# Triangular inversion up to blocks of 32 on side-by-side diagonal blocks, in a DeltaNet, SSD and expert-mixer layer

## The diff under test

Up to level 4 only the four diagonal blocks of 32x32 of a matrix are kept. They lie side by side, a [128, 32] strip for each head, in the tile `xx`, with X and XT next to each other (a = 0 and 1). The products of the first step and of levels 1 to 4 become one 32x32x32 product for each diagonal block and head, and the first step makes the transposed start on TensorE as well. VectorE's mask takes 128x128 elements a group in place of 128x512; X and XT are added in one step of 128x256 in place of two of 128x512. After level 4 VectorE spreads the strips over whole matrices: XT into [128, 512] and, in the tiles of 128 rows, X into [64, 256] (two steps a group), and a new semaphore `whole` tells TensorE and ScalarE that this is done. Level 5 now reads 32-row operands where it read 64 rows, and joins X only in the first 64 rows; level 6 makes the same products. The mask table shrinks to fit.

```diff
+BLK = 1 << BLOCKED
+NMASK = (2 + BLOCKED) * BLK + P
+
+
+def diagonal(rows):
+
+    return [slice(r, min(r + BLK, rows)) for r in range(0, rows, BLK)]
...
-                if l < levels - 1:
+                if BLOCKED <= l < levels - 1:
...
+        boxes = diagonal(R)
+        flat = lambda n: B[n].rearrange("p s i n -> p (s i n)")
+        half = 2 * SUB * HD
+        xx = flat("X")[:, half:2 * half].rearrange("p (s a i n) -> p s a i n", s=2, a=2, i=SUB)
+        X64 = flat("X")[0:HD, 0:half].rearrange("p (s i n) -> p s i n", s=2, i=SUB)
+        t32 = flat("T1")[:, 0:2 * SUB * BLK].rearrange("p (s i n) -> p s i n", s=2, i=SUB)
+        T64 = flat("T1")[:, half:2 * half].rearrange("p (s i n) -> p s i n", s=2, i=SUB)
...
-                            last = mm(bank[b][0:R, i * P:i * P + R], atp[0:R, s, i, 0, 0:R], ident[0:R, 0:R], start=True, stop=True)
+                            for d in boxes:
+                                mm(bank[b][d, i * BLK:(i + 1) * BLK], atp[d, s, i, 0, d], ident[d, d.start:d.start + BLK],
+                                   start=True, stop=True, skip_group_check=True)
+                        for i in range(SUB):
+                            for d in boxes:
+                                n, at_ = d.stop - d.start, P + i * BLK
+                                last = mm(bank[b][d, at_:at_ + n], ident[d, d], atp[d, s, i, 0, d],
+                                          start=True, stop=True, skip_group_check=True)
+                                if n < BLK:
+                                    last = mm(bank[b][d, at_ + n:at_ + BLK], ident[d, d], ident[d, 0:BLK - n],
+                                              start=True, stop=True, skip_group_check=True)
...
                                 if l == 1:
                                     pe.wait_ge(S["inverse"], 2 * hf + s + 1)
                                 else:
+                                    U.taken(pe, "XT", hf, s, l - 1)
+                                if l > BLOCKED:
                                     U.taken(pe, "X", hf, s, l - 1)
-                                    U.taken(pe, "XT", hf, s, l - 1)
                                 b = U.open(pe, "T", hf, s, l)
-                                for i in range(SUB if l >= BLOCKED else 0):
-                                    for low, high in squares(l):
-                                        last = mm(bank[b][low, i * P + high.start:i * P + high.stop], atp[high, s, i, 0, low],
-                                                  X[high, s, i, high], start=True, stop=True, skip_group_check=True)
-                                for i in range(SUB if l < BLOCKED else 0):
-                                    last = mm(bank[b][0:R, i * P:i * P + R], atp[0:R, s, i, 0, 0:R], X[0:R, s, i, 0:R], start=True, stop=True)
+                                for i in range(SUB):
+                                    if l < BLOCKED:
+                                        for d in boxes:
+                                            last = mm(bank[b][d, i * BLK:(i + 1) * BLK], atp[d, s, i, 0, d], xx[d, s, 0, i, :],
+                                                      start=True, stop=True, skip_group_check=True)
+                                    elif l == BLOCKED:
+                                        for low, high in squares(l):
+                                            last = mm(bank[b][low, i * BLK:(i + 1) * BLK], atp[high, s, i, 0, low], xx[high, s, 0, i, :],
+                                                      start=True, stop=True, skip_group_check=True)
+                                    else:
+                                        last = mm(bank[b][HD:P, i * HD:(i + 1) * HD], atp[0:HD, s, i, 0, HD:P], X64[:, s, i, :],
+                                                  start=True, stop=True, skip_group_check=True)
                                 U.filled(last, "T", hf, s, l)
...
                                 U.taken(pe, "T", hf, s, l)
-                                if l < levels - 1:
+                                if BLOCKED <= l < levels - 1:
                                     b = U.open(pe, "X", hf, s, l)
-                                    for i in range(SUB if l >= BLOCKED else 0):
-                                        for low, high in squares(l):
-                                            whole = slice(low.start // HD * HD, low.start // HD * HD + HD)
-                                            last = mm(bank[b][low, i * P + high.start:i * P + high.stop], XT[whole, s, i, low],
-                                                      T1[whole, s, i, high], start=True, stop=True, skip_group_check=True)
-                                    for i in range(SUB if l < BLOCKED else 0):
-                                        last = mm(bank[b][0:R, i * P:i * P + R], XT[0:R, s, i, 0:R], T1[0:R, s, i, 0:R], start=True, stop=True)
+                                    for i in range(SUB):
+                                        last = mm(bank[b][BLK:HD, i * BLK:(i + 1) * BLK], xx[BLK:HD, s, 1, i, :], t32[BLK:HD, s, i, :],
+                                                  start=True, stop=True, skip_group_check=True)
                                     U.filled(last, "X", hf, s, l)
                                 b = U.open(pe, "XT", hf, s, l)
-                                for i in range(SUB if l >= BLOCKED else 0):
-                                    for low, high in squares(l):
-                                        whole = slice(low.start // HD * HD, low.start // HD * HD + HD)
-                                        last = mm(bank[b][high, i * P + low.start:i * P + low.stop], T1[whole, s, i, high],
-                                                  XT[whole, s, i, low], start=True, stop=True, skip_group_check=True)
-                                for i in range(SUB if l < BLOCKED else 0):
-                                    last = mm(bank[b][0:R, i * P:i * P + R], T1[0:R, s, i, 0:R], XT[0:R, s, i, 0:R], start=True, stop=True)
+                                for i in range(SUB):
+                                    if l < BLOCKED:
+                                        for d in boxes:
+                                            n = d.stop - d.start
+                                            if l < levels - 1:
+                                                mm(bank[b][d, i * BLK:(i + 1) * BLK], xx[d, s, 1, i, 0:n], t32[d, s, i, :],
+                                                   start=True, stop=True, skip_group_check=True)
+                                        for d in boxes:
+                                            n = d.stop - d.start
+                                            last = mm(bank[b][d, P + i * BLK:P + (i + 1) * BLK], t32[d, s, i, 0:n], xx[d, s, 1, i, :],
+                                                      start=True, stop=True, skip_group_check=True)
+                                    elif l == BLOCKED:
+                                        for low, high in squares(l):
+                                            last = mm(bank[b][high, i * BLK:(i + 1) * BLK], t32[low, s, i, :], xx[low, s, 1, i, :],
+                                                      start=True, stop=True, skip_group_check=True)
+                                    else:
+                                        last = mm(bank[b][0:HD, i * HD:(i + 1) * HD], T64[HD:P, s, i, :], XT[HD:P, s, i, HD:P],
+                                                  start=True, stop=True, skip_group_check=True)
...
+                    pe.wait_ge(S["whole"], 2 * hf + 2)
...
+                                act.wait_ge(S["whole"], 2 * hf + s + 1)
                                 if l < levels - 1:
                                     b = U.ready(act, "X", hf, s, l)
+                                    U.read(cp(X64[BLK:HD, s, :, 0:BLK], per4(b)[BLK:HD, 0].rearrange("p (i n) -> p i n", i=SUB)), "X", hf, s, l)
+                                b = U.ready(act, "XT", hf, s, l)
+                                if l == BLOCKED:
                                     for low, high in squares(l):
-                                        last = cp(B["X"][low, s, :, high], per4(b)[low, :, high])
-                                    U.read(last, "X", hf, s, l)
-                                b = U.ready(act, "XT", hf, s, l)
-                                for low, high in squares(l):
-                                    last = cp(B["XT"][high, s, :, low], per4(b)[high, :, low])
+                                        last = cp(XT[high, s, :, low], per4(b)[high, 0].rearrange("p (i n) -> p i n", i=SUB))
+                                else:
+                                    last = cp(XT[0:HD, s, :, HD:P], bank[b][0:HD, 0:SUB * HD].rearrange("p (i n) -> p i n", i=SUB))
...
-                mask = lambda l: bc_mid(masks[0:R, l, 0:R], SUB)
-                heads4 = lambda b: bank[b][0:R, :].rearrange("p (h n) -> p h n", h=SUB)[:, :, 0:R]
```

(59 more changed lines are left out.)

## What the kernel has to compute

```python
# per head and chunk: g = log decay, beta = write strength
cum = jnp.cumsum(gc, axis=-1)
decay = jnp.exp(jnp.where(causal, cum[..., :, None] - cum[..., None, :], -jnp.inf))
kk = jnp.einsum('bhid,bhjd->bhij', kc, kc)
a_mat = jnp.where(strict, bc[..., :, None] * kk * decay, 0.0)
rhs = jnp.concatenate([bc[..., None] * vc, (bc * jnp.exp(cum))[..., None] * kc], axis=-1)
sol = lax.linalg.triangular_solve(a_mat + eye, rhs, left_side=True, lower=True, unit_diagonal=True)
...
# the rest of the layer: x -> LN -> one projection -> [gated DeltaNet (above) | Mamba-2 SSD] -> one projection -> LN
# then the expert mixer, per token: top 16 of 128*128 experts in each of 8 heads
act = jax.nn.gelu(jnp.einsum('thkd,td->thk', u_tab[idx], xb).astype(jnp.float32), approximate=False)
return jnp.einsum('thk,thkd->td', (gate * act).astype(xb.dtype), v_tab[idx])
```

## Baseline

| | value |
|---|---|
| Time, median of three | 5006.22 us |
| Profiled execution, its own time | 5011.02 us |
| Its span | 5009.2 us |
| Granted TensorE clock, mean | 0.806 |
| TensorE busy | 3401.7 us (68%) |
| VectorE busy | 3190.9 us (64%) |
| GpSimd busy | 2651.6 us (53%) |
| ScalarE busy | 723.7 us (14%) |
| HBM traffic over the span | 302 GB/s |

### Its profile

How to read it: one execution, slowest core, us unless ns; L and a number is a source line. 1 busy time by engine, 2 the same in 40 slices (tenths; PEclk the granted TensorE clock), 3 DMA queues, 4 the chain that set the end, 5 groups by cost and what they waited for, 6 DMA issues and landing times. The chain is left out here.

```text
span 5009.2 us, 53151 instructions
## 1 busy us (share of the span) xinstructions
PE 3401.7 (68%) x17745; PEld 1949.0 (39%) x17745; DVE 3190.9 (64%) x7030; ACT 723.7 (14%) x2596; POOL 2651.6 (53%) x2240
## 2 busy tenths in 40 slices
PE   7978377598887576565589988756656564565516
PEld 6665362254462362253144446235225312321101
DVE  5335896588544896688568744389667855664370
ACT  2131110021210210210022121021020101000000
POOL 1000376455525575676545543557568657736565
PEclk9988668699989678777789998877877776677658
DMA  5453578899849789999979884978999998879897
GB/s 187 143 194 118 180 259 325 310 346 343 343 150 367 286 302 372 363 331 360 365 275 340 298 302 164 363 282 304 370 367 317 358 346 297 302 305 357 307 374 286
DMA packets 460477, 1497.55 MB, mean 299 GB/s; under 512 B 53184, under 2 KB 115456, under 8 KB 447632
## 3 DMA queue, kind: packets, MB, share of 16 engines
q0 software_dynamic: 317952, 1141.01, 62.5%
q1 hardware_dynamic: 121040, 330.55, 17.7%
q10 hardware_dynamic: 21216, 22.60, 1.4%
HBM read 1455.22 MB, written 55.52 MB: 302 GB/s over the span
## 5 line engine op out<-in xcount | busy, mean ns | idle before, releaser
L2169 POOL DMA_INDIRECT e_ring<-peer_u,e_idx x1024 | 1330.4, 1299 | 881.7 <-issue 412.1
L2169 POOL DMA_INDIRECT e_ring<-peer_v,e_idxT x1024 | 1115.6, 1089 | 926.9 <-PE e_ff L2340 491.6
L2225 DVE CUSTOM_DVE_ANT_0 e_ring<-e_ring,e_x 128x1024 f32<-128x1024 f32 x1024 | 1222.7, 1232 | 246.6 <-DMA e_ring<-peer_u,e_idx 231.6
L2340 PE MATMUL e_ff<-e_ring,e_strips 128*32 128x512 f32 x4096 | 676.2, 793 | 547.4 <-DMA e_ring<-peer_v,e_idxT 451.3
L363 PE MATMUL p_ps<-p_hT,p_w 128*128 128x256 f32 (+2 forms) x1728 | 570.4, 485 | 0.0
L2340 PEld LDWEIGHTS e_ff<-e_ring,e_strips 128*32 128x32 f32 x4096 | 148.0, 130 | 965.7 <-issue 963.5
L363 PEld LDWEIGHTS p_ps<-p_hT,p_w 128*128 128x128 f32 x1728 | 328.8, 195 | 207.4 <-issue 127.9
L387 PE MATMUL p_ps<-p_w,p_hT 128*128 128x512 f32 (+1 forms) x576 | 251.9, 600 | 0.0
L1322 PE MATMUL bank<-X,atp 128*128 128x128 f32 (+1 forms) x1120 | 170.7, 305 | 93.6 <-DVE XT L1764 57.8
L1941 DVE MAX8 top<-kb_kdec 128x8 f32<-128x128 f32 (+1 forms) x144 | 40.3, 280 | 300.3 <-ACT kb_kdec L1672 277.9
L1336 PE MATMUL bank<-T,XT 128*128 128x128 f32 (+1 forms) x1088 | 167.3, 304 | 91.4 <-DVE T L1772 91.4
(11 more groups left out here) (392 smaller groups left out, 5106.4 us busy)
## 6 DMA issues: line engine op xcount, KB each, us to landing
p_w<-w_in SPq DMA_DIRECT2D x156, 512.0 KB, 3.6
wbuf<-wc SPq DMA_DIRECT2D x56, 1024.0 KB
wbuf<-w_out SPq DMA_DIRECT2D x40, 1024.0 KB
e_ring<-peer_v,e_idxT POOLq DMA_INDIRECT x1104
atp<-w_out SPq DMA_DIRECT2D x16, 1024.0 KB
kb_kdec<-w_out SPq DMA_DIRECT2D x16, 1024.0 KB, 13.6
atp<-wc SPq DMA_DIRECT2D x16, 1024.0 KB
e_ring<-peer_u,e_idx POOLq DMA_INDIRECT x1024
```

What stands on the lines that cost most here:

```text
L2169: g.indirect_dma_start(out=self.ring[:, plan.slot(i), :], out_offset=None, in_=table[:, :], in_offset=at, bounds_check=NEXP - 1, oob_is_er ...
L2225: v.tensor_tensor_reduce(out=self.ring[0:U, i, :], in0=self.ring[0:U, i, :], in1=self.x[0:U, :], scale=1.0, scalar=0.0, op0=ALU.mult, op1= ...
L2340: last = nc.tensor.matmul(self.ff[i][32 * j:32 * j + 32, :], self.strips[:, p.strip_of[t] % NSTRIP, j, 31 - s:63 - s], self.ring[:, self.s ...
```

## Expected

TensorE and VectorE hand work to each other in the inversion; VectorE limits where dot products lie between, gathers nearly in the fifth tile. Savings of 84, 72, 12 and 12 us make 180, less 15 for the clock: 4840 us, range 4765 to 4920.

## Measured

Run time went up by 2.6%.

The changed kernel takes 5143.82 us (median of nine runs, 5135.87 to 5158.27) beside 5018.64 us for the kernel before (median of ten, 4997.93 to 5028.1). The ratio is 1.0259, with a 95% interval of 1.0241 to 1.0277: 125 us slower, where 166 us faster was forecast, and outside the range.

A forecast was written before the change was run, and what follows sets the result against it.

The forecast's parts named there:

- VectorE loses 14 us in each half: VectorE's work in the inversion, per half of a tile, was to fall from 22 us to about 8 us.
- TensorE does the small products in 10 us a half, 15 us less than before: In a half's inversion, 448 small products at 0.69 us for 32 were to replace 25 us of large ones.
- The halves without much else between lose 14 us: Six halves of the first, third and sixth tiles were to lose about 14 us each, 84 us together.
- The halves where VectorE is the limit lose 12 us: Six halves of the second, fourth and seventh tiles, gathers having room, were to lose about 12 us each, 72 us.
- The fifth and eighth tiles lose 3 us a half: Their four halves, which wait for gathers, were to lose 3 us each, 12 us together.
- The two halves of the packed tile: With shorter steps and three levels, the packed tile was to lose 12 us in all.
- A lower clock costs 15 us: 15 us taken off the saving, since shorter, sparser products may lower the granted clock and slow what stands beside them.
- The way to a slower kernel that was named: Small products don't overlap, cost 0.1 us each, 45 us in place of 25; ends near 5100 us; slower given 0.03.
- the halves' savings were taken to reach the end whole: The savings of all the tiles' halves were summed to 180 us and taken off the kernel's time, less 15 us.

## Afterwards

### Why the prediction was wrong

**The main cause.** Cutting the products of the first step and of levels 1 to 4 into 32x32x32 pieces gave TensorE more than four times as many of them, 896 records in a half of a tile in place of 208, and here TensorE did not run them without pausing. In the changed kernel it stands idle 262 us in the middle of these products, where no engine made it wait; in the kernel before 26 us. With one product of 128 columns in place of four of 32 (the same columns, waits and VectorE steps, a quarter of the small products, with one head's blocks given to four), 181 us of this idle time and 142 us of TensorE's busy time went, and the kernel went from 5144 to 4953 us: 1.2% under the 5008 us of the kernel before beside it.

**VectorE loses 14 us in each half: right.** In the second half of the fourth tile its busy time fell from 55.75 to 41.07 us, 14.7 us. But work saved on VectorE saves time only while VectorE is the limit. TensorE's gaps took over: the stretch went from 56.6 to 62.3 us, with VectorE waiting up to 9.1 us at a time.

**TensorE does the small products in 10 us a half, 15 us less than before: the step that failed.** By the timelines, busy time and gaps together, TensorE spent 36 us on them in the mean half of a full tile, 15 us of that in gaps, where the large products took 30 us; with the wide products it was 16 us. So TensorE needed 6 us more a half where 15 us less was forecast. The price came from one short burst, 32 records in 0.69 us, in a stage without gathers, and was used for a train 28 times as long. (It also took a product for one record, where it gives two; the quiet rate proved about twice as good, 64 in 0.75 us, so the two errors cancelled, by luck.) A burst shows how fast TensorE runs a few products, not how it runs 900.

**What the gaps are is known in part.** TensorE's instructions come in transfers of 16,384 bytes, and by the count of transfers and instructions each brings 256 of them, 128 product records with their weight loads. Some 42 us of the gaps, in 27 pieces, stand at the same place of such a block and end 2.2 to 2.9 us after a transfer began: TensorE had used up its instructions. In the second half of the first tile, with no gathers, five of these took 8.9 us. The other 220 us are gaps of some 0.4 or 1.1 us, mostly four or five records apart, while gathers run, although 306 further instructions had landed in the median. That these come from the number of small products is shown by the run with the wide ones; by what means stays open.

The Trainium skill, "Runtime: NRT & Kernel Launch", Terms, says that each engine has an instruction memory that works as a queue and is refilled in blocks of 16 KiB. The trace agrees: 145 packets for 2.38 MB before and 234 for 3.83 MB after are 16.4 KB each.

**The halves without much else between lose 14 us: wrong.** The six halves of the first, third and sixth tiles lost 16 us together, in place of 84; one that lasted 42.5 us lasted 42.5 us. The second half of the first tile, with no gathers, lost most: 39.7 us before, 31.9 us after, and 18.6 us with the wide products. That loss of 21 us shows what the change saves there when the gaps are gone.

**The halves where VectorE is the limit lose 12 us: wrong in sign.** The six of the second, fourth and seventh tiles grew from 338 to 347 us.

**The fifth and eighth tiles lose 3 us a half: wrong in sign.** Their four halves grew from 273 to 316 us. The gathers press hardest there, and the small products paid most. The two halves of the packed tile, of which 12 us less was forecast, took 175 us and then 177 us.

**A lower clock costs 15 us: not the main cause.** The mean granted clock did fall, from 0.806 to 0.754. But with the wide products it was 0.767, and the kernel beat the one before; in the second half of the fourth tile it was 0.56 with them and 0.54 without, and that half took 43.9 us with them and 62.3 without. And with extra small products added to the old kernel the clock was 0.809, and the kernel was 241 us slower. What the lower clock costs by itself no run shows.

**The way to a slower kernel that was named came near what happened.** It said that small products might not overlap and cost 0.1 us each under the expert traffic, 45 us a half, and end near 5100 us. In the second half of the fourth tile TensorE did spend some 45 us on them, 26 us busy and 19 us in gaps. But the products did overlap where they ran; the price was the gaps. It was given 3 chances in 100, though nothing in the rows spoke against it.

**The second error: the halves' savings were taken to reach the end whole.** With the wide products the 18 halves lost 141 us, as much as the forecast hoped for within a quarter (180 us), and the span only 50 us. Some 90 us came back between the inversions; in the changed kernel it is about 80 us. VectorE waits longer for u rows: 231.6 us in the kernel before and 301.1 us with the wide products. Two things are seen beside it. After a quicker inversion VectorE runs up to eleven dot products in a row, and a gather of GpSimd stands for 8 to 13 us until the run is over, with a DMA share of 0.00. And an inversion that ends earlier can have fewer rows landed in the ring of 12, which was argued and not measured. Making VectorE wait for the gathers either left the longest held-off gathers as they were or cost 114 us itself, so which of the two brings the 90 us is not settled.

### What to carry to other kernels

Before a large product is cut into small ones, count the instructions as well as the columns: a rate read from a short burst holds only for a short burst, and for the traffic beside which it was read. With heads side by side, the same narrow blocks can stream through one wide moving operand where the stationary side is shared; where it isn't, fewer and larger products that compute unused parts can be the quicker ones, as here (5019 against 5144 us). And when an engine's work shrinks, read which engine or queue ends its waits next: here the gain was first eaten by TensorE's gaps and then, without them, in good part by the gathers.

### What the hardware showed that was not expected

In a long train of small products TensorE stopped in two ways. It ran out of instructions 27 times, for 0.6 to 2.8 us and 42 us in all, always at the same place of a block of 256, and mostly while the DMA engines were nearly idle. And while gathers ran, it often stood for some 0.4 or 1.1 us after four or five records, 220 us in all, with mostly 0.72 or 1.42 us from one group to the next, although 306 further instructions had landed in the median. The same products ran 64 in 0.75 us in the stage without gathers, so four in 0.72 us are 15 times slower and four in 1.42 us 30 times.

A gather's issue on GpSimd, 0.99 us by itself, stood for 12.7 us through eleven back-to-back dot products of VectorE, and the DMA engines ran dry. The Trainium skill, "SBUF — State Buffer", section "SBUF: two separate sides", says that GpSimd shares a pair of ports with VectorE, that certain VectorE operations lock it for a whole instruction, and that GpSimd then can't write descriptors, so that DMA engines sit idle. The trace agrees in the idle engines (share 0.00 for 12.8 us) but differs in the length: the hold lasted through eleven instructions, not one, while in the kernel before, gathers issued beside the same back-to-back dot products took 1.98 us each. What decides between the two is not settled by these runs.
